# First loads in another order, and expert weights released by quarters, in a transformer block with 32 routed experts

### What is the reference?

```python
mod = jax.nn.silu(c) @ w_ada[l] + b_ada[l]                # w_ada 1024 x 6144
sh1, sc1, g1, sh2, sc2, g2 = jnp.split(mod[:, None, :], 6, axis=-1)
h = rms_norm(x, norm1_g[l]) * (1.0 + sc1) + sh1
proj = h @ w_in[l]                                        # w_in 1024 x 2824
a_out = diff_attention(...)                               # 4 heads, two softmaxes, factor lambda
b_out = dsa_attention(...)                                # 8 heads, top-128 keys by an indexer
x = x + g1 * (jnp.concatenate([a_out, b_out], axis=-1) @ w_out[l])
h2 = rms_norm(x, norm2_g[l]) * (1.0 + sc2) + sh2
x = x + g2 * moe(h2, ...)
# moe: logits = h2 @ router_w + router_b; the top 4 of 32 experts for each token, gates = softmax
# for each expert e and its tokens xb:
#     g = minimum(xb @ w_gate[e] + b_gate[e], 7); u = clip(xb @ w_up[e] + b_up[e], -7, 7)
#     y += gate * ((g * sigmoid(1.702 * g) * (u + 1)) @ w_down[e] + b_down[e])   # 1024 x 1024 each
```

### What was edited?

At the start: SyncE issues w_ada part 1 first, then x, then part 0; every part comes in two halves with a semaphore each. ScalarE's queue takes the identity, the small rows and the constants. GpSimd clears its tiles first and issues its small loads after the last transpose of x. PE transposes six of the eight column groups of x between part 1 and part 0, and the other two in the middle of the first projection step, which waits for hT slice by slice. The lambda and gain work moves to step 3 of the projections. In the expert stage: gate_done, up_done1 and down_done count quarters (4 per block, starting at 3), and each 1 MB load waits for its own quarter.

```diff
             def ada(j, s):
-                sp.dma_start(slot[s], w_ada[:, j * D:(j + 1) * D]...).then_inc(sem(f"ada_loaded{s}"), 16)
+                for hf in range(2):
+                    sp.dma_start(slot[s][:, 4 * hf:4 * hf + 4, :],
+                                 w_ada[512 * hf:512 * hf + 512, j * D:(j + 1) * D]...) \
+                        .then_inc(sem(f"ada_loaded{s}_{hf}"), 16)
-            # constants, ident, 7 loads of small rows: now on ScalarE's queue
+            ada(1, 1)
             for t in range(NT):
                 sp.dma_start(xt[:, t, :], x[t * P:(t + 1) * P, :]).then_inc(sem(f"x_loaded{t}"), 16)
-            ada(1, 1)
             ada(0, 0)
...
+            def expert(kind, e, dst, s, freed=None):
+                for q in range(WQ):
+                    if freed is not None:
+                        sp.wait_ge(sem(freed[0]), sp.snap(freed[1] + q))
                     sp.dma_start(dst[:, ks, :], src...).then_inc(sem(f"{kind}_loaded{s}_{q}"), 16)
...
-                    last = sp.snap(blocks_before(e - 1))
-                    sp.wait_ge(sem("gate_done"), last)
-                    whole("gate", x_e, GATE, s)
-                    sp.wait_ge(sem("up_done1"), last)
-                    whole("up", x_e, UP, s)
-                    sp.wait_ge(sem("down_done"), last)
-                    whole("down", x_e, DOWN, s)
+                    last = sp.snap(blocks_before(e - 1) * WQ)
+                    whole("gate", x_e, GATE, s, ("gate_done", last))
+                    whole("up", x_e, UP, s, ("up_done1", last))
+                    whole("down", x_e, DOWN, s, ("down_done", last))
...
         def _(pool):
+            # the memsets, and the wait for xT_done >= KT, now ahead of the ten small loads
...
+            act.dma_start(ident, ...); act.dma_start(H[...], ...) x7; act.dma_start(CT, ...)
...
             mod_part(1)                 # each half of k now waits for ada_loaded{s}_{k // 4}
             mod_columns(1)
+            for k in range(6):
+                x_transposes(k)
             mod_part(0)
             mod_columns(0)
-            tile_transposes(xt, "xT_done", "hT_act", "hT_dve", ...)
-            pe.wait_ge(sem("hT_act"), 4)
-            pe.wait_ge(sem("hT_dve"), 4)
...
                 for k in range(KT):
+                    if n == 0:
+                        if k == 4:
+                            x_transposes(6)
+                            x_transposes(7)
+                        hT_ready(k)
                     ins = pe.matmul(bank[n % 2][:, 0:w], hT[:, k, t * P:(t + 1) * P], WIN[:, ch % 2, k, 0:w], ...)
...
+            for name in ("gate_done", "up_done1", "down_done"):
+                pe.sem_inc(sem(name), WQ - 1)
...
-                        ins.then_inc(sem("gate_done"), 1)
+                            if k % 2:
+                                ins.then_inc(sem("gate_done"), 1)
...
+                                if hf == 1 and k % 2:
+                                    ins.then_inc(sem("up_done1"), 1)
...
-                        ins.then_inc(sem("down_done"), 1)
+                                if hf == 1:
+                                    ins.then_inc(sem("down_done"), 1)
...
             mod_evac(1)
+            own(stt(amp[:, 0:8], mod[:, 8:16], 1.0, cols[:, 8:16], ALU.add, ALU.mult), "amp1_ready", 1)
             mod_evac(0)
...
+                if n == 3:
+                    lambda_and_gains()
```

More of the change, by code:

```diff
@@ L178, in build @@
         rows = H[0:72, 0:P]
-        lamb = H[:, 1024:1280]
+        lamb = SMALL[:, 2048:2304]
         xT = xT_.rearrange("p (h q s) -> p h q s", h=2, q=Q)
@@ L269, in ada @@
             def ada(j, s):
-                sp.dma_start(slot[s], w_ada[:, j * D:(j + 1) * D].rearrange("(k p) n -> p k n", p=P)) \
-                    .then_inc(sem(f"ada_loaded{s}"), 16)
+                for hf in range(2):
+                    sp.dma_start(slot[s][:, 4 * hf:4 * hf + 4, :],
+                                 w_ada[512 * hf:512 * hf + 512, j * D:(j + 1) * D].rearrange("(k p) n -> p k n", p=P)) \
+                        .then_inc(sem(f"ada_loaded{s}_{hf}"), 16)
             def win(ch):
@@ L309, in _ @@
             paired = {"gate": True, "up": True, "down": True}
-            def expert(kind, e, dst, s, parts=range(WQ)):
-                for q in parts:
+            def expert(kind, e, dst, s, freed=None):
+                for q in range(WQ):
+                    if freed is not None:
+                        sp.wait_ge(sem(freed[0]), sp.snap(freed[1] + q))
                     ks = slice(q * KT // WQ, (q + 1) * KT // WQ)
@@ L317, in expert, with whole @@
                         .then_inc(sem(f"{kind}_loaded{s}_{q}"), 16)
-            def whole(kind, e, dst, s):
-                expert(kind, e, dst[s], s)
+            def whole(kind, e, dst, s, freed=None):
+                expert(kind, e, dst[s], s, freed)
             for t in range(NT):
@@ L381, in _ @@
         def _(pool):
+            for tile in [BK, IK, AK1, AK1 + 2]:
+                pool.memset(QKT[64:128, tile, :], 0.0)
+                ins = pool.memset(QKT[0:64, tile + 1, :], 0.0)
+            pool.wait_ge(sem("xT_done"), KT)
+            for h in range(4):
+                ins = pool.memset(AK2[64:128, h, :] if h % 2 == 0 else AK2[0:64, h, :], 0.0)
+            ins.then_inc(sem("zeros_ready"), 1)
             small = [(gains[:, 0:64], a_q_norm_g), (gains[:, 64:128], a_k_norm_g), (gains[:, 128:192], b_q_norm_g),
@@ L392, in _ @@
                            router_w.rearrange("(q p two) e -> p q two e", p=P, two=2)).then_inc(sem("small_loaded"), 16)
[L395 to L401, removed]
             pool.wait_ge(sem("xhat2_ready"), 1)
@@ L483, in _ @@
         def _(act):
+            act.dma_start(ident, consts[:, C_ID:C_ID + P]).then_inc(sem("rows_loaded"), 16)
+            for i, (src, n) in enumerate(((c, 8), (norm1_g, 8), (norm2_g, 8), (b_ada, 48))):
+                act.dma_start(H[8 * i:8 * i + n, 0:P], src.rearrange("a (r q) -> (a r) q", q=P)) \
+                    .then_inc(sem("rows_loaded"), 16)
+            for i, src in enumerate((norm2_g, b_ada[:, 3 * D:4 * D], b_ada[:, 4 * D:5 * D])):
+                act.dma_start(H[4 * i:4 * i + 4, P:3 * P], src.rearrange("a (r q) -> (a r) q", q=2 * P)) \
+                    .then_inc(sem("rows_loaded"), 16)
+            act.dma_start(CT, consts[:, 0:C_ALL]).then_inc(sem("rows_loaded"), 16)
             act.wait_ge(sem("cols_ready"), 1)
@@ L507, in _ @@
             mod_copy(0)
-            act.wait_ge(sem("lam_dot"), 2)
-            act.activation(sm[:, 2:4], sm[:, 0:2], ACT.Exp).then_inc(sem("lam_exp"), 1)
+            act.wait_ge(sem("mod_read"), 2)
             act.wait_ge(sem("amp1_ready"), 1)
@@ L512, in _ @@
                 act.wait_ge(sem("xT_done"), k + 1)
-                act.activation(hT[:, k, :], bank[k % 4][:, :], ACT.Identity, bias=mod[:, k:k + 1],
+                act.activation(hT[:, k, :], bank[k if k < 6 else k - 4], ACT.Identity, bias=mod[:, k:k + 1],
                                scale=amp[:, k:k + 1]).then_inc(sem("hT_act"), 1)
@@ L540, in _ @@
             for n, (ch, t) in enumerate(steps):
+                if n == 3:
+                    act.wait_ge(sem("lam_dot"), 2)
+                    act.activation(sm[:, 2:4], sm[:, 0:2], ACT.Exp).then_inc(sem("lam_exp"), 1)
                 act.wait_ge(sem("proj_done"), n + 1)
@@ L645, in _ @@
                 b1 = act.snap(b + 1)
-                act.wait_ge(sem("gate_done"), b1)
+                act.wait_ge(sem("gate_done"), b1 * WQ + WQ - 1)
                 act.activation(gsb, bank[0][:, 0:DQ], ACT.Copy).then_inc(sem("gsb_ready"), 1)
@@ L651, in _ @@
                 act.activation(sg_, gc_, ACT.Sigmoid, scale=ALPHA).then_inc(sem("sig_ready"), 1)
-                act.wait_ge(sem("up_done1"), b1)
+                act.wait_ge(sem("up_done1"), b1 * WQ + WQ - 1)
                 act.activation(usb[:, P:DQ], bank[3][:, 0:P], ACT.Copy).then_inc(sem("usb_ready1"), 1)
@@ L657, in _ @@
         def _(pe):
-            pe.wait_ge(sem("const_loaded"), 32)
-            pe.wait_ge(sem("rows_loaded"), 16 * 7)
+            pe.wait_ge(sem("rows_loaded"), 16 * 9)
             for par in range(2):
@@ L668, in mod_part @@
                 n = order.index(j)
-                pe.wait_ge(sem(f"ada_loaded{s}"), 16 * (j // 2 + 1))
                 if n:
@@ L672, in mod_part @@
                 for k in range(KT):
+                    if k % 4 == 0:
+                        pe.wait_ge(sem(f"ada_loaded{s}_{k // 4}"), 16 * (j // 2 + 1))
                     for q in range(4):
@@ L686, in mod_columns, with x_transposes, hT_ready @@
                 ins.then_inc(sem("mod_cols"), 1)
[L688 to L697, removed]
+            def x_transposes(k):
+                for t in range(NT):
+                    if k == 0:
+                        pe.wait_ge(sem("xhat_ready"), t + 1)
+                    ins = pe.transpose(bank[k if k < 6 else k - 4][:, t * P:(t + 1) * P],
```

(31 more changed lines are left out.)

### What does the profiler show before the change?

One profiled execution on the slowest core, in us unless ns is written; L12 is line 12 of the kernel. 1 busy time (PEld: TensorE's weight loads), 2 busy tenths in 40 slices (PEclk: granted clock), 3 DMA queues, 4 the chain that ended last, 5 costly groups with the idle time before them and its releaser, 6 DMA issues.

```text
span 1649.4 us, 53723 instructions
## 1 busy us (share of the span) xinstructions
PE 1438.4 (87%) x22298; PEld 907.2 (55%) x22299; DVE 626.9 (38%) x1872; ACT 251.0 (15%) x679; POOL 323.8 (20%) x510
## 2 busy tenths in 40 slices
PE   2998897679776887999999999999999999998885
PEld 1554444545543554666666666666666666654553
DVE  1154688665645421223232222333323223322221
ACT  1121222333421000111000011110000111100000
POOL 2000000000001221322232322222322322222222
PEclk9999998789986897999999999999999999999998
DMA  9474103000035699697979799999999999999994
GB/s 331 150 289 154 51 1 153 1 17 1 14 124 217 262 411 415 253 414 273 411 278 410 274 412 390 390 411 396 410 395 412 412 412 410 410 415 413 414 413 154
DMA packets 88411, 477.14 MB, mean 289 GB/s; under 512 B 10516, under 2 KB 21752, under 8 KB 39160
## 3 DMA queue, kind: packets, MB, share of 16 engines
q1 hardware_dynamic: 72808, 454.92, 67.2%
q0 software_dynamic: 15568, 21.79, 6.4%
HBM read 462.11 MB, written 16.65 MB: 290 GB/s over the span
## 4 chain that ended last, share of the span: by engine, by line
PE 49%; DMA 23%; DVE 14%; SPq 7%; ACT 4%; issue 3%; DVEq 0%; POOL 0%; ACTq 0%; POOLq 0%
DMA W<-w_down 19%; PE psum L988 12%; PE psum L967 10%; PE psum L725 7%; SPq L315 6%; PE psum L952 5%; PE psum L776 4%; DMA W<-w_up 2%; DMA W<-w_ada 2%; PE psum L974 1%; DVE SMALL L1406 1%; DVE SMALL L1401 1%; ACT SMALL L651 1%; PE psum L841 1%; PE psum L674 1%
## 5 line engine op out<-in xcount | busy, mean ns | idle before, releaser
L952 PE MATMUL psum<-W,SMALL 128*32 128x128 f32 x9984 | 339.5, 280 | 10.1 <-DMA W<-w_up 10.1
L988 PE MATMUL psum<-W,SMALL 128*32 128x256 f32 x4992 | 313.8, 390 | 30.5 <-DMA W<-w_down 24.1
L967 PE MATMUL psum<-W,SMALL 128*32 128x256 f32 x4992 | 289.2, 384 | 26.6 <-issue 22.5
L952 PEld LDWEIGHTS psum<-W,SMALL 128*32 128x32 f32 x9984 | 280.0, 109 | 46.6 <-DMA W<-w_up 13.6
L967 PEld LDWEIGHTS psum<-W,SMALL 128*32 128x32 f32 x4992 | 162.1, 111 | 145.6 <-issue 44.3
L988 PEld LDWEIGHTS psum<-W,SMALL 128*32 128x32 f32 x4992 | 146.0, 111 | 146.5 <-DMA W<-w_down 34.8
L1401 DVE TENSOR_TENSOR SMALL<-psum,biasT 128x256 f32<-128x256 f32 x78 | 33.2, 425 | 457.1 <-PE psum L974 457.1
L725 PE MATMUL psum<-W 128*128 128x512 f32 (+1 forms) x384 | 157.5, 565 | 1.0 <-ACT W L513 1.0
L476 POOL DMA_INDIRECT acc_scratch<-SMALL,gidx x78 | 123.8, 1587 | 73.3 <-POOL SMALL L473 66.2
L647 ACT ACTIVATE SMALL<-psum 128x256 f32<-128x256 f32 x78 | 30.0, 385 | 678.4 <-PE psum L967 678.4
L461 POOL COPY SMALL<-SMALL 128x256 f32<-128x256 f32 x78 | 31.2, 400 | 444.7 <-PE psum L928 439.1
(11 more groups left out here) (275 smaller groups left out, 1299.1 us busy)
## 6 DMA issues: line engine op xcount, KB each, us to landing
W<-w_up SPq DMA_DIRECT2D x128, 1024.0 KB, 28.4
W<-w_down SPq DMA_DIRECT2D x128, 1024.0 KB, 28.0
W<-w_gate SPq DMA_DIRECT2D x128, 1024.0 KB, 26.9
W<-w_ada SPq DMA_DIRECT2D x6, 4096.0 KB, 16.9
W<-w_in SPq DMA_DIRECT2D x5, 2048.0 KB, 7.8
W<-w_out SPq DMA_DIRECT2D x1, 4096.0 KB, 17.7
W<-x SPq DMA_DIRECT2D x4, 512.0 KB, 9.4
W<-x SPq DMA_DIRECT2D x1, 2048.0 KB, 7.9
```

What stands on the lines that cost most here:

```text
L952: ins = pe.matmul(bank[2 + hf][BS * q:BS * q + BS, 0:P], xT[:, k % 2, k // 2, :], w, start=(k == 0), stop=(k == KT - 1))
L967: ins = pe.matmul(bank[0][BS * q:BS * q + BS, 0:DQ], xT[:, k % 2, k // 2, :], GATE[s][:, k, DQ * q:DQ * q + DQ], start=(k == 0), stop=(k = ...
L988: ins = pe.matmul(bank[6][BS * q:BS * q + BS, 0:DQ], aT[:, 4 * hf + i, :], DOWN[s][:, k, DQ * q:DQ * q + DQ], start=(k == 0), stop=(k == K ...
```

### What were the times without the change?

| | before |
|---|---|
| runs | 1652.26 us median of 3 (1645.54 to 3500.81) |
| the profiled execution | 1651.25 us, span 1649.4 us |
| granted TensorE clock, mean | 0.943 |
| PE busy | 1438.4 us (87%) |
| VectorE, GpSimd, ScalarE busy | 626.9, 323.8, 251.0 us |
| HBM read, over the span | 462.11 MB, 290 GB/s |

### Did it help?

The edit saved 0.82% of the run time.

| | before | after |
|---|---|---|
| median | 1652.47 us (1645.54 to 3500.81, 4 executions) | 1638.09 us (1635.99 to 1638.73, 4 executions) |
| ratio, 95% interval | | 0.9918 [0.9898, 0.9938] |
| the profiled execution | 1651.25 us, span 1649.4 us | 1638.40 us, span 1636.6 us |
| granted TensorE clock, mean | 0.943 | 0.937 |
| PE busy | 1438.4 us | 1441.6 us |

The account below looks back on a forecast made before the run. The prediction took the start to be bound by loads and PE in the expert loop to wait for down weights. It summed 1652 - 13 (start) - 16 (expert loop) = 1623 us, range 1608 to 1638.

Parts of the forecast that it names:

- the release by quarters: Expert loop: freeing buffers in quarters lets the next load start up to 2.6 us earlier; 16 us in all.
- Loads first: Kernel start: 6 to 8 us for earlier landing, 3.3 for halves, 3 to 4 for transposes, table load, lambda, less 1: 13.
- Multiplying the first half of ada part 0 while the second half lands: Kernel start, before the first projection: saves 3.3 us, half of the 6.60 us of ada products.
- PE waits 2.5 us per pair for down weights: Expert loop: a six-block pair takes 78.54 us where six blocks at 12.67 are 76.0; the difference was called wait.
- four six-block pairs: Expert loop: an earlier next load takes about the 2.5 us wait off each of these pairs, 10 us.
- four five-block pairs: Expert loop, after the six-block pairs: within 1 us of the full queue, 4 us together.
- The first pair: Start of the expert loop: gives 1 to 2 us.
- From block 50 on: Expert loop from 1235 us on: the queue is full, so this part gains nothing but keeps the lead.
- The other side: Expert loop: if nine extra semaphore increments cost PE 0.6 us a block, 78 blocks lose 47 us, ending near 1670.

### Why the prediction missed: the size of the wait in the expert pairs, and the clock

29 us were forecast, 14.4 measured. The main cause: the wait for down weights in the expert stage was a third of what the forecast took it for, so the release by quarters gave 8.0 us there (892.86 to 884.81 us) and not 16. Most of the rest is lost ahead of that stage and behind it, where TensorE ran at the low clock more often; the forecast had no term for the clock.

- **Loads first: the sum came, its terms only in part.** The forecast was 13 us from the new order of loads, transposes in the wait, halves and the moved lambda work. The first projection starts 13.9 us earlier (36.95 against 50.84 us); by themselves the first loads measured 1638.3 us against 1653.2, and at equal clock they are worth 12.3 us (a fit over 63 executions of six kernels, in which 0.001 of the mean granted clock goes with 1.0 us). Two things went otherwise than forecast. Multiplying the first half of ada part 0 while the second half lands was to save 3.3 us; PE came to the part at 29.70 us, did not stop for it, and the 64 products took 3.66 us where they had taken 6.60, as the clock was 1.00 behind the transposes and no longer 0.55: 2.9 us, and luck as far as the forecast goes. And the end of the wait is now the first chunk of w_in, no longer the ada weights.
- **What the first loads lost again in the profiled execution.** Of 13.9 us, 3.1 went at once: PE idled for w_in and had the low clock for eight products (6.49 us, 3.44 once 24 idle transposes filled the wait), and 0.9 for the two groups of transposes in the middle of the step; 0.8 came back, and the lead was 10.7 us where attention began. Another 3.0 went in the attention and output projection stage, with the same work at a clock of 0.87 instead of 0.90. The expert stage began 7.2 us earlier. No term of the forecast was for the clock. The Trainium skill, "TensorE: Matmul & The Clock Gate", section "What's actually happening", has the point where the clock changes vary from run to run; the traces here agree: with the first loads alone the same eight products behind the wait took 6.43 us in one execution and 5.40 in another. The first expert block began at 546.7 us in the one and at 540.0 in the other.
- **The failed step: "PE waits 2.5 us per pair for down weights".** The 2.5 us were a six-block pair's 78.54 us less six steady blocks of 12.67. The true wait for down weights cost 0.7 to 1.0 us in such a pair. The rest is time at each change of expert, which no weight ends: some 1.2 us where the short expert begins and 0.7 where the long one does, and it is there with quarters too (a stop of 0.99 and one of 0.49 us, in which PE waits for nothing that the profile shows). So four six-block pairs gave 3.2 us (lead 7.2 to 10.4), not 10. A subtraction of a steady pace counts every other stop as the wait; the timeline row with its releaser tells which stop it is.
- **The rest of the expert stage.** The four five-block pairs gave 4.8 us (10.4 to 15.2) where 4 were forecast. The first pair gave nothing where 1 to 2 were forecast. From block 50 on, where the DMA queue is full, the lead stayed at 15.2 us for 16 blocks, as forecast. The quarters alone, with the first loads of before, measured 1645.5 us against 1652.0.
- **The mechanism was right, and narrower.** The stops for down weights go when loads restart earlier, and the gate matrix is enough for that: with gate alone by quarters the stage takes 885.2 us to block 66, against 884.8 with all three.
- **The end.** The last stop for weights ends 15.6 us earlier, but in the profiled execution the last down and gate products ran at the low clock and took 2.9 us more, so 12.8 us are left.
- **The other side, 0.6 us a block for nine increments, did not come:** blocks inside an expert take 12.67 us before and after.

So 29 forecast less 8 for the expert stage is 21, against 19.4 at equal clock. The executions of the comparison had a mean clock of 0.937 to 0.940 instead of 0.943, which goes with 3 to 6 us by the fit, and gave 14.4. Whether the clock was low there by chance or by the change is not shown.

### What carries over to other kernels?

Before a difference of a period and a sum of steady blocks is called a wait, look at each stop in the timeline and at what ended it: a change of loop has a price of its own. The idle time in front of the row is the least that a stop costs; here 0.43 us idle went with 0.64 us of block time. When a buffer is freed in pieces, try which matrix's pieces count: here the first in the order of loads brought all of it. Where PE idles for a few us, look whether the work behind it pays with half the clock, and set the clock beside medians that are a few us apart.

### What did the runs show of the hardware?

- Filling a wait with 24 idle transposes (2.62 us) made the work behind it start later by 0.43 us and end earlier by 2.6: eight products in 3.44 us instead of 6.49.
- Two executions of one program, on two chips, reached the same point at 546.7 and 540.0 us; executions of the kernel before ran from 1644.75 us at a mean clock of 0.951 to 1655.09 at 0.943, and 0.001 of the clock goes with 1.0 us in the fit.
- Semaphore increments on matmuls that run back to back cost no time that shows: 64 gate products take 3.66 us with one increment and with four.
